# A hybrid decoder step on one core: 32-row products, other sums and an earlier cache fetch ahead of the experts

### Which function is being tuned?

```python
def decoder_layer(x, mem_k, mem_v, conv_hist, sc_hist, s0, p, chunked):
    h = rmsnorm(x, p['g_mix'])
    u = h @ p['w_in']
    conv_out, conv_new = conformer_mixer(...)      # GLU, 31-tap depthwise convolution, layernorm, silu
    q, k, v, g, beta, sc_new = gdn_inputs(...)     # 4-tap convolution, silu, q and k to unit length
    o, s_new = gdn_chunked(...) or gdn_recurrent(...)
    o = rmsnorm(o, p['g_onorm']) * jax.nn.silu(z)
    x = x + jnp.concatenate([conv_out, o]) @ p['w_out']
    x = x + cross_attn(rmsnorm(x, p['g_xattn']), mem_k, mem_v, p['w_xq'], p['w_xo'])
    x = x + moe(rmsnorm(x, p['g_moe']), ...)       # 32 experts, top 4, 12.6 MB of weights each
    return x, conv_new, sc_new, s_new
# gdn_chunked uses, for tokens i and j of a chunk, exp(cumsum(g)_i - cumsum(g)_j) and beta per token and head.
# layernorm: mean and variance over the 512 channels of the convolution.
# cross_attn: the prompt attends to keys and values made from mem_prompt (new_mem_k_prompt is m @ w_mk,
# m = rmsnorm(mem_prompt)); each of the 8 sample tokens has its own cached K and V, (256, 4, 256).
```

### Which lines change?

Five things are changed together. The rows of the cumulated decays and of beta, which were made by four products of ones with 128-row masked tiles, are now made from one transpose (`row_t`) of a padded tile, masked once into `row_blocks`, and four products over 32 rows each. The layer norm's column sums, four accumulated products each, become two additions on VectorE (`chunk_sums`) and one product. ScalarE takes the squares of q and k between its copies of the projections, and the norms of k before the decays; the norms of q come after them. The jobs `decay_small`, `row_t`, `l2`, `o_norm`, `mk`, `ln_mean`, `mv` and `mk_t` stand in another order. The first five cache loads are issued ahead of weight group 12 instead of group 14, and the caches, `mem_prompt` and the stores of the memory's K and V are laid out with two neighbouring tokens on a partition, 8 KB, instead of two rows of 4 KB.

```diff
 (jobs)
+        if f == 5:
+            jobs += [("decay_small",)]
...
+        if f == 7:
+            jobs += [("row_t",)]
...
-    jobs += [("z", 0), ("tail_g", 2), ("decay_small",)]
+    jobs += [("z", 0)] + [("l2", f) for f in (4, 5, 6, 7)] + [("tail_g", 2)]
     jobs += [("decay_row", 0), ("decay_row", 1), ("beta_row", 0), ("beta_row", 1)]
-    jobs += [("l2", f) for f in (4, 5, 6, 7, 0, 1, 2, 3)] + [("z", 1), ("kk", 0), ("kk", 1), ("z", 2)]
+    jobs += [("l2", f) for f in (0, 1, 2, 3)] + [("z", 1), ("kk", 0), ("kk", 1), ("z", 2)]
...
-    jobs += [("mk", 1), ("mk", 2), ("mk", 3)]
-    jobs += [("o_norm", h) for h in range(4)] + [("mk_t", j) for j in range(4)]
-    jobs += [("ln_mean",), ("mv", 0), ("ln_var",), ("mv", 1)]
+    jobs += [("mk", 1), ("mk", 2)] + [("o_norm", h) for h in range(4)] + [("mk", 3), ("ln_mean",), ("mv", 0)]
+    jobs += [("mk_t", j) for j in range(4)] + [("ln_var",), ("mv", 1)]
...
 (SyncE)
-                src = (cache_k if i < TS else cache_v)[0, i % TS].rearrange("(t p) h d -> p t (h d)", p=P)
+                src = (cache_k if i < TS else cache_v)[0, i % TS].rearrange("(p t) h d -> p t (h d)", p=P)
...
-                if g == 14:
+                if g == 12:
                     for i in range(NKV):
                         load_kv(i)
...
 (TensorE)
-            def column_sums(key, sq, n, width):
+            def column_sums(key, n):
                 open_bank(pe, key)
-                for i, k in enumerate(range(n)):
-                    m = pe.matmul(ps(key)[:, 0:width], ones[:, :], sq[:, k, 0:width], start=(i == 0), stop=(i == n - 1))
-                filled(m, key)
+                pe.wait_ge(sem("ln_sum"), n)
+                filled(pe.matmul(ps(key)[:, 0:T], ones[:, :], sig[:, 0, :], start=True, stop=True), key)
...
                 elif kind in ("decay_row", "beta_row"):
-                    c = key[1]
-                    src = (inv_x if kind == "decay_row" else inv_t)[c]
-                    open_bank(pe, key)
-                    pe.wait_ge(sem(kind), c + 1)
-                    filled(pe.matmul(ps(key)[:, :], ones[:, :], src.rearrange("p h n -> p (h n)"), start=True,
+                    j = key[1] + (2 if kind == "beta_row" else 0)
+                    open_bank(pe, key)
+                    wait_drained(pe, "row_t")
+                    filled(pe.matmul(ps(key)[:, :], ones[32 * j:32 * j + 32, :],
+                                     row_blocks[32 * j:32 * j + 32].rearrange("p h n -> p (h n)"), start=True,
                                      stop=True), key)
+                elif kind == "row_t":
+                    open_bank(pe, key)
+                    pe.wait_ge(sem("row_pad"), 1)
+                    filled(pe.transpose(ps(key)[:, 0:P], row_pad.rearrange("p j r -> p (j r)"), ident[:, :]), key)
...
 (ScalarE: the squares of q and k inside the loop over the projections; the norms of k ahead of the decays)
+                if 2 <= f < 2 * H + 2:
+                    act.wait_ge(sem("qkv_silu"), f - 1)
+                    act.activation(mix_sq[:, f - 2, :], qkv[:, f - 2, :], ACT.Square).then_inc(sem("qk_sq"), 1)
...
+            inverse_lengths(1)
             act.wait_ge(sem("gs"), 1)
             act.activation(ge, gs, ACT.Exp).then_inc(sem("ge"), 1)
+            tail_g(2)
...
 (VectorE)
+            def decay_sums():
...
+                dve.tensor_copy(row_pad[:, 0:NT, 0:H], gs[:, 0:8].rearrange("p (c h) -> p c h", c=NT))
+                dve.tensor_copy(row_pad[:, NT:4, 0:H], beta[:, 0:NT, :]).then_inc(sem("row_pad"), 1)
...
+                if f == 5:
+                    decay_sums()
+                if f == 7:
+                    wait_filled(dve, "row_t")
+                    drained(dve.tensor_tensor(row_blocks, ps(("row_t",))[:, 0:P].unsqueeze(1).to_broadcast([P, H, P]),
+                                              fold[:, 0:H].unsqueeze(2).to_broadcast([P, H, P]), ALU.mult), ("row_t",))
-            for c in range(NT):
-                dve.tensor_tensor(inv_x[c], tri[:, :].unsqueeze(1).to_broadcast([P, H, P]),
-                                  g_log[:, c, :].unsqueeze(2).to_broadcast([P, H, P]), ALU.mult).then_inc(
-                    sem("decay_row"), 1)
...
+            def chunk_sums(v):
+                link(dve.tensor_tensor(sig, v[:, 0:2, 0:T], v[:, 2:4, 0:T], ALU.add))
+                dve.tensor_tensor(sig[:, 0, :], sig[:, 0, :], sig[:, 1, :], ALU.add).then_inc(sem("ln_sum"), 1)
+
+            dve.wait_ge(sem("conv_done"), CF)
+            chunk_sums(conv)
...
+            dve.wait_ge(sem("ln_sq"), 1)
+            chunk_sums(glu)
             wait_drained(dve, "ln_var")
```

More of the change, by code:

```diff
@@ L201, in bass_hymba_step @@
         state = carve(region_m, 7680, 512, "p (h n) -> p h n", h=H)
+        row_pad = inv_x[0].rearrange("p h n -> p (h n)")[:, 0:P].rearrange("p (j r) -> p j r", j=4)
+        row_blocks = inv_t[0]
         state_out = carve(scratch, 5120, 512, "p (h n) -> p h n", h=H)
@@ L477, in _ @@
                     wait_drained(sp, "k_tok", 1)
-                    sp.dma_start(mem_tok, mem_prompt[0].rearrange("(t p) d -> p t d", p=P)).then_inc(sem("mem_in"), 16)
+                    sp.dma_start(mem_tok, mem_prompt[0].rearrange("(p t) d -> p t d", p=P)).then_inc(sem("mem_in"), 16)
                 if g >= 4:
@@ L621, in _ @@
                     wait_drained(pool, "mk", 2 * hf + t)
-            pool.dma_start(o_mem_k[0, 0].rearrange("(t p) h d -> p t (h d)", p=P), mk_tok).then_inc(sem("mk_out"), 16)
+            pool.dma_start(o_mem_k[0, 0].rearrange("(p t) h d -> p t (h d)", p=P), mk_tok).then_inc(sem("mk_out"), 16)
             wait_drained(pool, "q_s")
@@ L633, in _ @@
                 wait_drained(pool, "mv", t)
-            pool.dma_start(o_mem_v[0, 0].rearrange("(t p) h d -> p t (h d)", p=P), mv_tok).then_inc(sem("mv_out"), 16)
+            pool.dma_start(o_mem_v[0, 0].rearrange("(p t) h d -> p t (h d)", p=P), mv_tok).then_inc(sem("mv_out"), 16)
             for d in range(8):
@@ L997, in _ @@
                 elif kind == "ln_mean":
-                    pe.wait_ge(sem("conv_done"), CF)
-                    column_sums(key, conv, CF, T)
+                    column_sums(key, 1)
                 elif kind == "ln_var":
-                    pe.wait_ge(sem("ln_sq"), 1)
-                    column_sums(key, glu, CF, T)
+                    column_sums(key, 2)
                 elif kind == "w_out":
@@ L1486, in z_copy, with inverse_lengths @@
                 drained(act.copy(zg[:, i, :], ps(("z", i))[:, 0:T]), ("z", i))
+            def inverse_lengths(n):
+                for f in range(4 * n, 4 * n + 4):
+                    wait_filled(act, "l2", f)
+                    drained(act.activation(inv_len[:, f, :], ps(("l2", f))[:, 0:T], ACT.Ln, bias=eps_t[:, 0:1]),
+                            ("l2", f))
+                for f in range(4 * n, 4 * n + 4):
+                    wait_drained(act, "l2", f)
+                v = inv_len[:, 4 * n:4 * n + 4, :]
+                act.activation(v, v, ACT.Exp, scale=-0.5, bias=0.0 if n else eps_t[:, 1:2]).then_inc(
+                    sem("inv_len"), 1)
             z_copy(0)
-            tail_g(2)
             silu_qkv(QF - 1)
-            for f in range(2 * H):
-                act.wait_ge(sem("qkv_silu"), f + 1)
-                act.activation(mix_sq[:, f, :], qkv[:, f, :], ACT.Square).then_inc(sem("qk_sq"), 1)
             ln_exp_table()
+            inverse_lengths(1)
             act.wait_ge(sem("gs"), 1)
             act.activation(ge, gs, ACT.Exp).then_inc(sem("ge"), 1)
+            tail_g(2)
             for c in range(NT):
@@ L1505, in _ @@
                         ("beta_row", c))
[L1507 to L1515, removed]
+            inverse_lengths(0)
             z_copy(1)
@@ L1568, in _, with mk_copy @@
             link(act.activation(m_rs, m_rs, ACT.Exp, scale=-0.5))
-            for j in range(4):
+            def mk_copy(j):
                 hf, t = divmod(j, 2)
@@ L1573, in _ @@
                         ("mk", j))
+            mk_copy(0)
             wait_drained(act, "s_rd")
@@ L1577, in _ @@
                 act.activation(mix[:, h, :], mix[:, H + h, :], ACT.Square).then_inc(sem("o_sq"), 1)
+            mk_copy(1)
+            mk_copy(2)
             for h in range(H):
@@ L1584, in _ @@
             act.activation(mix[:, 0:H, :], mix[:, 0:H, :], ACT.Exp, scale=-0.5).then_inc(sem("o_inv_root"), 1)
+            mk_copy(3)
             def mv_copy(j):
@@ L1589, in mv_copy @@
                         ("mv", j))
+            wait_drained(act, "ln_mean")
+            act.activation(glu[:, :, 0:T], conv, ACT.Square).then_inc(sem("ln_sq"), 1)
+            mv_copy(0)
             for j in range(4):
@@ L1594, in _ @@
                         ("mk_t", j))
-            wait_drained(act, "ln_mean")
-            act.activation(glu[:, :, 0:T], conv, ACT.Square).then_inc(sem("ln_sq"), 1)
-            mv_copy(0)
             act.wait_ge(sem("o_scaled"), 1)
@@ L1842, in gates @@
```

(31 more changed lines are left out.)

### What does the profiler show before the change?

The page is one execution under the profiler, slowest core; times in us unless marked ns, Lnnn a source line. Parts: engine busy times, 40 slices in busy tenths (PEclk is TensorE's granted clock), DMA queues, the critical chain, the costliest instruction groups (busy, mean ns, idle before and its releaser), DMA issues.

```text
span 1287.5 us, 17105 instructions
## 1 busy us (share of the span) xinstructions
PE 1255.8 (98%) x6490; PEld 602.3 (47%) x6490; DVE 442.5 (34%) x1263; ACT 217.6 (17%) x443; POOL 28.0 (2%) x74
## 2 busy tenths in 40 slices
PE   9999999999999999999999999999999999999997
PEld 7879855884853333343333333333333333333332
DVE  5768893155242222232222233222222332222222
ACT  3251225202231111111111111111111111111112
POOL 4000020010000000000000000000000000000000
PEclk9999999999999999999999999999999999999999
DMA  9421625799999999999999999999999999999994
GB/s 313 166 94 33 225 92 193 291 346 413 385 367 404 428 426 425 428 427 429 426 429 429 426 430 428 429 430 426 430 429 428 430 426 430 428 429 428 426 430 165
DMA packets 58090, 470.35 MB, mean 365 GB/s; under 512 B 7100, under 2 KB 7485, under 8 KB 32429
## 3 DMA queue, kind: packets, MB, share of 16 engines
q1 hardware_dynamic: 53582, 458.71, 86.1%
q0 software_dynamic: 2816, 9.80, 2.1%
q10 hardware_dynamic: 1647, 1.19, 0.3%
HBM read 463.97 MB, written 6.29 MB: 365 GB/s over the span
## 4 chain that ended last, share of the span: by engine, by line
PE 77%; DMA 19%; DVE 2%; ACT 1%; issue 1%; SPq 0%; POOL 0%; DVEq 0%; POOLq 0%
PE banks L1145 42%; PE banks L659 13%; DMA region_m<-in_w_gu 10%; DMA ring<-in_w_gu 8%; PE banks L1229 5%; PE banks L954 4%; PE banks L1195 2%; PE banks L1212 2%; PE banks L1207 1%; PE banks L724 1%; PE banks L840 1%; DMA region_m<-in_cache_mem_v 1%; PE banks L848 1%; DVE region_p L1936 1%; PE banks L1033 1%
## 5 line engine op out<-in xcount | busy, mean ns | idle before, releaser
L1145 PE MATMUL banks<-ring,region_p 128*64 128x512 f32 x2208 | 489.9, 595 | 12.7 <-DMA ring<-in_w_gu 12.6
L1145 PEld LDWEIGHTS banks<-ring,region_p 128*64 128x64 f32 x2208 | 153.2, 137 | 332.2 <-issue 296.0
L2247 DVE TENSOR_SCALAR region_p<-banks 128x512 f32<-128x512 f32 x32 | 22.1, 692 | 660.5 <-PE banks L1145 660.5
L1145 PE MATMUL banks<-region_m,region_p 128*64 128x512 f32 x736 | 164.7, 595 | 3.9 <-DMA region_m<-in_w_gu 3.9
L659 PE MATMUL banks<-hT,ring 128*128 128x264 f32 x512 | 117.2, 387 | 0.0
L659 PEld LDWEIGHTS banks<-hT,ring 128*128 128x128 f32 x512 | 95.9, 190 | 16.1 <-issue 0.4
L1145 PEld LDWEIGHTS banks<-region_m,region_p 128*64 128x64 f32 x736 | 50.8, 137 | 110.3 <-issue 97.2
L2210 DVE TENSOR_TENSOR xT<-xT,banks 128x264 f32<-128x264 f32 x248 | 89.6, 424 | 0.7
L1229 PE MATMUL banks<-region_p 64*128 64x264 f32 x496 | 82.1, 415 | 0.0
L1669 ACT COPY region_p<-banks 128x264 f32<-128x264 f32 x33 | 12.5, 380 | 355.9 <-PE banks L1207 355.9
L1229 PEld LDWEIGHTS banks<-region_p 64*128 64x128 f32 x496 | 52.0, 185 | 34.8 <-issue 30.4
(11 more groups left out here) (410 smaller groups left out, 931.1 us busy)
## 6 DMA issues: line engine op xcount, KB each, us to landing
ring<-in_w_gu SPq DMA_DIRECT2D x92, 2048.0 KB, 27.8
ring<-in_w_dn SPq DMA_DIRECT2D x46, 2048.0 KB, 30.7
region_m<-in_w_gu SPq DMA_DIRECT2D x30, 2048.0 KB, 27.3
region_m<-in_w_dn SPq DMA_DIRECT2D x16, 2048.0 KB, 32.1
ring<-in_w_in SPq DMA_DIRECT2D x5, 2048.0 KB, 13.9
ring<-in_cache_mem_k SPq DMA_DIRECT2D x7, 1024.0 KB, 15.7
late<-in_w_gu SPq DMA_DIRECT2D x6, 1024.0 KB, 14.1
ring<-in_cache_mem_v SPq DMA_DIRECT2D x5, 1024.0 KB, 9.9
```

The lines of the kernel that those rows point to most:

```text
L1145: ins = pe.matmul(bank[n][u * SLOTS:(u + 1) * SLOTS, :], lhs, rhs, start=start, stop=stop)
L2247: dve.tensor_scalar(xg, bank[0][:, :], 7.0, None, ALU.min).then_inc(sem("glu_clipped"), 1)
```

### How long did it take before?

| | |
|---|---|
| median of 3 runs | 1288.41 us (1287.96 to 1289.07) |
| the profiled execution, its own time | 1289.21 us |
| its span in the profile | 1287.5 us |
| TensorE busy | 1255.8 us, 98% |
| VectorE busy | 442.5 us, 34% |
| ScalarE busy | 217.6 us, 17% |
| DMA | 470.35 MB, mean 365 GB/s |
| chain that ended last | TensorE 77%, DMA 19%, VectorE 2%, ScalarE 1% |

### What was predicted before the run?

The prediction took the expert weight stream, paced by TensorE's arrival at the experts, as the bound. Some 6.5 us of TensorE work plus 7 us from earlier caches made 13.5 us: 1275 us, range 1266 to 1283 us.

### Did it help?

The edit hardly moved the run time (-0.32%).

The changed kernel takes 1282.67 us (median of 11 runs, 1281.41 to 1287.84) where the kernel before takes 1287.95 us in the same session. The ratio is 0.9968, 95% interval 0.9959 to 0.9977: 4.1 us of 1288, between 3.0 and 5.3 us. The two medians lie further apart, 5.3 us; the single times of the changed kernel spread more (1281.41 to 1287.84 us) than those of the kernel before (1285.76 to 1289.07 us).

The account below looks back on a forecast made before the run.

Parts of the forecast that it names:

- What bounds the kernel: From about 380 us the expert weight stream at 428 GB/s bounds; when TensorE reaches the experts counts, if DMA keeps up.
- The caches, 7 us forecast: Ahead of the experts TensorE stands 9.27 us for a V cache; fetching five caches earlier wins 7 us of it.
- The second half of the argument: Five caches, 5.2 MB or 12 us, fill the empty queues at 210 to 220 us, so later transfers come due earlier.
- The rows, 2.5 us forecast: Four row products fall from 3.68 us to about 0.8 us, plus 0.4 us for the transpose: 2.5 us less.
- the wait ahead of that product: TensorE's 1.35 us wait ahead of L823, the first product of k with k, goes with the new order.
- The forecast's 0.8 us for four overlapping products: The four 32-row products overlap and cost about 0.8 us, judged from 12 products in 1.03 us.
- Layer norm and the order around it, 2.9 us forecast net: Both column sums together save 2.7 us, the 1.18 us wait goes, and 1 us is taken off for VectorE's additions.
- the 1.18 us wait: TensorE's wait of 1.18 us ahead of L971, at the layer norm, goes with the new order.
- The 1 us set aside for the additions on VectorE: At the layer norm, the mean's product waits for two VectorE additions behind the convolution: 1 us lost.
- the forecast for TensorE's own work, 6.5 us with the rows: Ahead of the experts, shorter rows and column sums and two waits gone, less 1 us: some 6.5 us won.
- The forecast's way to no gain: Fifth cache waits for the memory keys' store, holding query weights; TensorE stands some 10 us, about 1292 us; slower: chance 0.05.
- The cache rows of 8 KB: The longer cache rows count as nothing, as the full queues run at their rate already.

### Why was the prediction wrong in size?

**Faster, by a third of what was forecast.** Forecast were 13.5 us and 1275 us (1266 to 1283); measured were 4.1 us (3.0 to 5.3) by the ratio 0.9968, and a median of 1282.67 us. The direction was right, and the range held the median only at its edge. The gain that came was made ahead of the experts on TensorE's own way, with the layer norm's sums and the order around them (4.1 us) and with the rows and the order of jobs, squares and norms (2.7 us). The 7 us that the forecast put on the earlier cache fetch were never there, and some 2 us of what TensorE had won were lost again in a wait for a PSUM bank.

**What bounds the kernel: right.** The forecast said that TensorE's arrival at the experts counts, as the stream of weights cannot go on before their slots come free. From the first expert product to the end, eight profiled executions took 922.3 to 923.8 us, wherever that product stood between 356.8 and 363.9 us. The spread of 1.5 us inside that is as large as the smaller effects told below. In the changed kernel TensorE waits for weights only from about 890 us on, mostly 1.24 us at a time; up to there it lives on the lead of the stream. In the changed kernel the DMA engines stand still just before TensorE frees the first slots. Windows of it, in the columns busy us by engine, then granted clock, DMA share and GB/s:

```profile
356.00:358.00 2.00, 1.74 (x10) 0.76 (x10) 0.42 (x2) 1.37 (x4) 0.00 (x0) 0.95 0.25 102
358.00:360.00 2.00, 2.00 (x12) 0.73 (x10) 0.00 (x0) 1.01 (x1) 0.00 (x0) 1.00 0.02 8
360.00:362.00 2.00, 2.00 (x12) 0.86 (x10) 0.00 (x0) 0.00 (x0) 0.00 (x0) 1.00 0.00 0
362.00:364.00 2.00, 2.00 (x12) 0.82 (x10) 0.00 (x0) 0.00 (x0) 0.00 (x0) 1.00 1.08 262
```

The ring, the ten slots that the weights go through, was full at 358 us, and the next fetch, released by TensorE, came at 361.10 us. Bytes that come still earlier are worth nothing there.

**The caches, 7 us forecast: the step that failed most.** The forecast took a piece of the chain, 9.27 us of DMA for a V cache at 309.03 us, as time in which TensorE stood. It did not: TensorE was at work on other products meanwhile, and its own wait for that transfer was 0.4 us, in the kernel before by the view of waits (L1081 are the sample tokens' products with the V caches):

```profile
PE banks L1081 <- DMA region_m<-in_cache_mem_v: 0.4, 1, 0.4
PEld banks L1081 <- DMA region_m<-in_cache_mem_v: 1.3, 1, 1.3
```

The early fetch alone, put into the kernel before, gave a ratio of 1.000 (0.9991 to 1.0009), though it filled the empty stretch with 409 GB/s. Taken out of the changed kernel it gave 0.9972 against 0.9968. In the kernel before, its part is 0.6 us of TensorE's time at most, from the first product with `w_out` to the last projection ahead of the experts (101.51 us, 100.87 us with the early fetch); in the changed kernel that stage takes 100.90 us with it and 100.88 us without. The second half of the argument failed with it: 12 us of transfers moved ahead saved nothing here, where the ring was full when the experts began. The Trainium skill, "Perfetto Trace Analysis", section "Identifying Dependency Chains", advises to look at the semaphores that an instruction itself waits for. The view of waits does that here, and shows 0.4 us in place of the chain's 9.27 us.

**The rows, 2.5 us forecast: 0.3 us.** This is the term for making the rows of decays and beta with one transpose and four products over 32 rows. The products shrank by 2.1 us, from 3.68 to 1.56 us. But behind them TensorE waits for ScalarE and VectorE, which make the norms and decays: in the changed kernel it stands 0.37 us for ScalarE ahead of the last of the norms' sums and 0.43 us ahead of the projection that follows. With the 128-row products put back and all else kept, both waits are gone, and TensorE came from its first transpose to the first product of k with k in 70.45 us, 0.3 us more than in the changed kernel (70.18 us) and 2.4 us less than before the change (72.90 us). So most of that stage's 2.7 us comes from the rest of the change there, the new order of jobs, squares and norms; 1.35 us of it is the wait ahead of that product, which went as forecast. The order was not tried by itself. The forecast's 0.8 us for four overlapping products was also too low: they took 1.56 us. It was taken from products of 32 rows by 64 columns of the array, 12 in 1.03 us; the new ones are 32 by 128. The Trainium skill says in "TensorE: Matmul & The Clock Gate", section "Why this matters for your kernels": "K=32 single mm = same time as K=128; gain is tile concurrency". This trace agrees: a single instruction of the row products takes 640 ns in the median over 32 rows and 592 ns over 128, and all 8 took 1.56 us over 32 rows, where they overlap, and 3.68 us over 128.

**Layer norm and the order around it, 2.9 us forecast net: 4.1 us.** From the first product with the memory's weights to the first with `w_out` it took 52.25 us before and 48.15 us in the changed kernel, and 48.15 or 48.16 us in every variant that keeps this part. Two column sums became two instructions each, from 8, and the 1.18 us wait went. The 1 us set aside for the additions on VectorE was not lost; the sums were ready in time. So the forecast for TensorE's own work, 6.5 us with the rows, was close to what the stages show together, 2.7 and 4.1 us, but by other shares: the sum came out near partly by luck, as the rows gave 2.2 us less than forecast and the order more.

**The bank, put at nothing by the forecast: TensorE stood 2.08 us.** This, with the end of the stream told next, is why the kernel gained less than TensorE had won. TensorE's jobs ahead of the experts write PSUM bank n mod 8 by their number n, and the added transpose, early in the list, made 209 jobs of 208. It turned all later banks by one and put the expert count, which VectorE reads last, into a bank that the first gather of the expert's tokens writes. TensorE stood 2.08 us for it. Reading the count earlier, with nothing else changed, took that wait from 2.30 to 0.35 us; trading the last two jobs took it to 0.32 us; and leaving out the added job removed it and made the kernel 2.7 us faster than the changed one (ratios 0.9947 and 0.9968), although the old, longer row products were back. So the 32-row part, as it stands here, very likely costs the kernel more than it wins; the intervals of the two (0.9934 to 0.9960, 0.9959 to 0.9977) touch. In time the traded jobs gave 0.4 us (ratio 0.9965) and the early read 1.3 us (0.9956 against 0.9966 beside it), with intervals that overlap. The price of the bank in the kernel's time is therefore not known closer than that; the 2.7 us hold something else besides.

**The end of the stream, not foreseen either: about 1 us.** In the changed kernel one of the last weight transfers, issued at 1181.15 us, took 35.08 us to land; with the 128-row products back and the added job gone it took 1 us less. TensorE waits 2.34 us for it in place of 1.25 us (2.0 to 2.7 us in the five profiled executions with the added job), and the 16 instructions behind the wait run at half clock (5.09 to 5.35 us in place of 3.65 us). The last 95 us took 94.84 to 95.27 us in those five, also where the bank's wait was gone, and 93.97 to 94.05 us in the three without it. All timed executions fit this: the mean granted clock is 0.9953 over the 41 timed executions with the added job and 0.9966 over the 50 without it, and within a kernel the time rises by some 0.9 us for each 0.001 that the clock is lower. An estimate from a straight line through all these times, taken at a clock of 0.996: the changed kernel is 5.0 us faster than the one before, and it would be 0.9 us faster still with the last two jobs traded, 1.3 us with the early read and 1.2 us with the 128-row products back, each within some 0.8 us. So at the same clock the three ways of freeing the bank are worth the same, and the rest of the 2.7 us goes with the clock. The clock is in part the change's own doing, and the estimate leaves that part out. The late landing goes with the added job in all eight profiled executions; that the job itself brings it about, and by what way, is not shown.

**The account.** By TensorE's stages, without those at half clock: 2.7 us to the first product of k with k, 4.1 us around the layer norm up to `w_out`, 0.6 us from there to the last projection, 2.1 us lost at the gather. That makes 5.3 us, at the upper end of the measured 3.0 to 5.3 us and close to the 5.0 us at the same clock. The 6.6 us between the two profiled spans hold 0.7 us of an earlier first transpose of x and different places of the half clock besides. The forecast's way to no gain, a fifth cache that holds up the query weights, did not happen: that stage became 0.6 us shorter. The cache rows of 8 KB, put at nothing, were not tried by themselves.

### What carries over to other kernels?

Where resources go round by a running number (banks, slots), a job added anywhere moves every later one: look at who shares a bank at each hand-over, above all at the seam to the next phase, and let the last reader of a bank read it early. A DMA piece in the chain that ended last is not idle time of the engine behind it: take the idle time from that engine's own waits, and fill an empty stretch of the queues only where that time is more than nothing. A product made shorter wins only what the engine does not spend waiting behind it. Where the granted clock differs from execution to execution, compare kernels also at the same clock.

### What did the runs show of the hardware?

TensorE's granted clock fell to 0.50, 1.2 in place of 2.4 GHz, for 3.5 us at a time and more, in a kernel that keeps it 98% busy. While TensorE was at work, such stretches stood within 20 to 25 us in one of the eight profiled executions, within 150 to 160 us in three, around 350 us in seven, and near 1216 us in the five with 209 jobs. What the engine did before differs: at the gather of the changed kernel it had stood 2.08 us and near 1216 us 2.34 us, while in the kernel before the clock fell at the transposes without such a wait, and behind its waits of 1.24 to 1.42 us for weights it did not fall. The 24 transposes ahead of the routing took 2.79 us at full clock and 4.22 us with the fall, the gather 2.96 and 4.64 us. In one execution of the changed kernel the clock was 0.83 in the mean from 340 to 350 us and 0.66 from 350 to 360 us, and the way from the last projection to the first expert product took 47.3 us in place of 45.0 us. So stages of single executions compare only if their clocks are looked at: one such stretch is a third of the whole effect here.
